# Chunked linear attention: both parts of the operands side by side in the state products, queries placed below the scores, and three gate products on rounded parts

## What was changed

In the state products the stationary operand now holds, for one head, 64 columns of rounded part and 64 of rest, and the moving operand 128 columns of rest and 128 of rounded part, taken from two places of one tensor; one matmul gives all four products in four quarters of the result. ScalarE moves one quarter and VectorE adds two others to it. States stand in partitions 0 to 63 of the tensor that also holds values in partitions 64 to 127 (and the other way round for the first chunk); queries are copied into the part of the score tensor that was zero for the other chunk, so that one matmul of 128 rows gives scores times values plus queries times state of one chunk. For tiles 5 to 7 the gate logarithms are split by VectorE, and the triangular sum is two fp32r matmuls instead of one float32 matmul. Decays and contributions are made head by head in partitions 64 to 127.

```diff
@@ -185,8 +185,11 @@
         ps = ctx.enter_context(nc.psum_tensor("ps", [P, 8, 512], F32))
-        w_raw, w_lo = split_in_place("w_raw", [P, RAW_SLOTS * UNIT + KEY_PAD])
-        w_hi = sb("w_hi", [P, HI_SLOTS * UNIT + KEY_PAD], F32R)
+        RAW_COLS, HI_COLS = RAW_SLOTS * UNIT + KEY_PAD, HI_SLOTS * UNIT + KEY_PAD
+        with ExitStack() as raw_only:
+            w_raw = sb("w_raw", [P, RAW_COLS], F32, raw_only)
+        w_parts = sb("w_parts", [P, RAW_COLS + HI_COLS], F32R)
+        w_lo, w_hi = w_parts[:, 0:RAW_COLS], w_parts[:, RAW_COLS:RAW_COLS + HI_COLS]
         consts = sb("consts", [P, C_TABLES])
         gains = sb("gains", [P, NGAIN])
         ones = sb("ones", [P, P])
...
@@ -470,10 +475,23 @@
             return ap.rearrange("p (b a c) -> p b a c", b=2, a=2)
-        def two_banks(bank):
-
-
-            return ps[:, bank:bank + 2, 0:2 * P].rearrange("p a (b c) -> p b a c", b=2)
+        def two_banks(bank, col=0, rows=slice(0, P)):
+
+
+            return ps[rows, bank:bank + 2, col:col + 2 * P].rearrange("p a (b c) -> p b a c", b=2)
+
+        def state_part(rows, bank, e):
+
+            return ps[rows, bank:bank + 2, :].rearrange("p b (a e c) -> p (b a) e c", a=2, e=2)[:, :, e, :]
+
+        def place_queries(g, turned, move):
+
+            for r in range(2):
+                for e in range(2):
+                    there, cols = slice((1 - e) * DK, (2 - e) * DK), slice(e * CHUNK, (e + 1) * CHUNK)
+                    dst = at[there, g * HEADS:(g + 1) * HEADS, cols].rearrange("p (b a) c -> p b a c", b=2)[:, :, r, :]
+                    last = move(dst, turned(r)[:, :, cols])
+            return last
         def xt_slot(n):
...
@@ -805,8 +823,19 @@
             copy(gla_t[:, 0:4, :], ps[:, 6, :].rearrange("p (b t) -> p b t", b=4))
             copy(gla_t[:, 4:8, :], ps[:, 7, :].rearrange("p (b t) -> p b t", b=4)).then_inc(gla_t_ready, 1)
-            act.wait_ge(proj_done, U_VG - U_Q + 1)
-            copy(v_own[:, 0:512], ps[:, 2, :], rstd[:, 0:1]).then_inc(v_ready, 1)
+            act.wait_ge(at_zeroed, 1)
+            act.wait_ge(gla_t_ready, 1)
+            place_queries(0, lambda r: gla_t[r * DK:(r + 1) * DK, 0:2, :], copy).then_inc(gla_q_ready, 1)
+
+            def values_of(g, bank):
+
+                act.wait_ge(proj_done, U_VG - U_Q + 1 + g)
+                for e in range(2):
+                    rows = slice(e * CHUNK, (e + 1) * CHUNK)
+                    last = copy(vs[rows, e, g * 512:(g + 1) * 512], ps[rows, bank, :], rstd[rows, 0:1])
+                last.then_inc(v_ready, 1)
+
+            values_of(0, 2)
             act.wait_ge(mem_loaded, 16)
             for kt in range(KT):
...
@@ -815,16 +844,11 @@
             def state_of(g, bank):
                 act.wait_ge(s_done, g + 1)
-                for r in range(2):
-                    rows = slice(r * DK, (r + 1) * DK)
-                    last = copy(state[rows, 0, 2 * g:2 * g + 2, :],
-                                ps[rows, bank, :].rearrange("p (b c) -> p b c", b=2)[:, :, r * DV:(r + 1) * DV])
-                last.then_inc(s_ready, 1)
-
-            state_of(0, 7)
+                copy(heads(vs[DK:P, 0, g * 512:(g + 1) * 512]), state_part(slice(0, DK), bank, 1)).then_inc(s_moved, 1)
+
+            state_of(0, 0)
             split_to(U_MK + 2)
-            act.wait_ge(proj_done, U_VG - U_Q + 2)
-            copy(v_own[:, 512:D], ps[:, 5, :], rstd[:, 0:1]).then_inc(v_ready, 1)
+            values_of(1, 5)
             state_of(1, 2)
             split_to(U_MK + 4)
...
@@ -1061,6 +1085,11 @@
                     dve.wait_ge(e_done, n - 2)
                 V.scalar_tensor_tensor(la_of(n) if n else la_own[:, :], ps[:, GATE_BANK, 0:GK_COLS], 0.0, ln_t[:, n % 2, :],
                                        ALU.min, ALU.subtract).then_inc(la_ready, 1)
+                if n > SPLIT_GATES:
+                    dve.wait_ge(la_ready, n + 1)
+                    dve.wait_ge(e_done, n - 1)
+                    chain.done(V.tensor_copy(la_parts[:, 0, :], la_of(n)))
+                    V.tensor_tensor(la_parts[:, 1, :], la_of(n), la_parts[:, 0, :].bitcast(F32), ALU.subtract).then_inc(la_split, 1)
             def gate_sum(n):
...
@@ -1228,43 +1258,56 @@
                     V.tensor_tensor(gate[:, :], gate[:, :], sig[:, :], ALU.mult).then_inc(swish_ready, 1)
                     lo_to(U_VR + 2)
+            dve.wait_ge(at_zeroed, 1)
             dve.wait_ge(ret_turned, 1)
             V.tensor_copy(ret_t[:, 0:4, :], ps[:, 0, :].rearrange("p (b t) -> p b t", b=4))
-            V.tensor_copy(ret_t[:, 4:6, :], ps[:, 1, 0:2 * P].rearrange("p (b t) -> p b t", b=2)).then_inc(ret_t_ready, 1)
-
-            dve.wait_ge(at_zeroed, 1)
+            place_queries(1, lambda r: ps[r * DK:(r + 1) * DK, 1, 0:2 * P].rearrange("p (b t) -> p b t", b=2), V.tensor_copy).then_inc(ret_t_ready, 1)
+
             dve.wait_ge(score_done, 1)
             def masked(c):
                 return mixer_table(c, P).bitcast(U32).unsqueeze(1).unsqueeze(1).broadcast_to([P, 2, 2, P])
-            def at_of(g):
-                return at[:, g * HEADS:(g + 1) * HEADS, :].rearrange("p (b a) c -> p b a c", b=2)
-
-            chain.done(V.copy_predicated(at_of(0), masked(C_CUM), two_banks(LOW_BANK)))
-            V.copy_predicated(at_of(0), masked(C_SUFC), two_banks(UP_BANK))
-            V.tensor_tensor(at_of(1), two_banks(RET_BANK), by_rows(mixer_table(C_DM, HEADS * P)), ALU.mult).then_inc(at_ready, 1)
+            def at_of(g, rows=slice(0, P)):
+                return at[rows, g * HEADS:(g + 1) * HEADS, :].rearrange("p (b a) c -> p b a c", b=2)
+
+            dve.wait_ge(gla_q_ready, 1)
+            chain.done(V.copy_predicated(at_of(0), masked(C_CUM), two_banks(SCORE_BANK)))
+            V.copy_predicated(at_of(0), masked(C_SUFC), two_banks(SCORE_BANK, 2 * P))
+            for e in range(2):
+                own = slice(e * CHUNK, (e + 1) * CHUNK)
+                last = V.tensor_tensor(at_of(1, own)[:, :, :, own], two_banks(RET_BANK, 0, own)[:, :, :, own],
+                                       by_rows(mixer_table(C_DM, HEADS * P)[own, :])[:, :, :, own], ALU.mult)
+            last.then_inc(at_ready, 1)
             for kt in range(KT):
                 dve.wait_ge(mem_hi_ready, kt + 1)
                 dve.wait_ge(mem_sq_ready, 1)
                 V.scalar_tensor_tensor(mem_lo[:, kt, :], mem_raw[:, kt, :], gains[:, G_MEM + kt:G_MEM + kt + 1],
                                        mem_hi[:, kt, :].bitcast(F32), ALU.mult, ALU.subtract).then_inc(mem_lo_ready, 1)
-            lo_to(U_MK + 2)
+
+            def first_state(g, bank):
+
+                whole = heads(vs[DK:P, 0, g * 512:(g + 1) * 512])
+                dve.wait_ge(s_moved, g + 1)
+                chain.done(V.tensor_tensor(whole, whole, state_part(slice(0, DK), bank, 0), ALU.add))
+                V.tensor_tensor(whole, whole, state_part(slice(DK, P), bank, 1), ALU.add).then_inc(s_ready, 1)
             def second_state(g, bank):
                 dve.wait_ge(contrib_done, g + 1)
                 dve.wait_ge(s_ready, g + 1)
-                for b in range(2):
-                    d = dec[:, b:b + 1] if g == 0 else consts[:, C_RDEC + b:C_RDEC + b + 1]
-                    for r in range(2):
-                        rows, c = slice(r * DK, (r + 1) * DK), b * 2 * DV + r * DV
-                        last = V.scalar_tensor_tensor(state[rows, 1, 2 * g + b, :], state[rows, 0, 2 * g + b, :], d[rows, :],
-                                                      ps[rows, bank, c:c + DV], ALU.mult, ALU.add)
+                for hd in range(HEADS):
+                    c = slice(g * 512 + hd * DV, g * 512 + (hd + 1) * DV)
+                    d = dec[:, hd:hd + 1] if g == 0 else consts[:, C_RDEC + hd:C_RDEC + hd + 1]
+                    last = V.scalar_tensor_tensor(vs[0:DK, 1, c], vs[DK:P, 0, c], d[DK:P, :], ps[DK:P, bank, hd * DV:(hd + 1) * DV],
+                                                  ALU.mult, ALU.add)
                 last.then_inc(s1_ready, 1)
-            second_state(0, 3)
+            first_state(0, 0)
+            lo_to(U_MK + 2)
+            second_state(0, 7)
+            first_state(1, 2)
             second_state(1, 4)
             lo_to(U_MK + 4)
...
@@ -1498,7 +1541,12 @@
                     pe.wait_ge(tables_loaded, 32)
                 pe.wait_ge(la_ready, n + 1)
                 dst = ps[:, GATE_BANK, 0:GK_COLS]
-                last = T.matmul(dst, mixer_table(C_SUF, P), la_of(n), start=True, stop=n == 1)
+                if n > SPLIT_GATES:
+                    pe.wait_ge(la_split, n - SPLIT_GATES)
+                    T.matmul(dst, later[:, :], la_parts[:, 0, :], start=True, stop=False)
+                    T.matmul(dst, later[:, :], la_parts[:, 1, :], start=False, stop=False)
+                else:
+                    last = T.matmul(dst, mixer_table(C_SUF, P), la_of(n), start=True, stop=n == 1)
                 if n > 1:
                     if n > 2:
```

(77 more changed lines are left out.)

## The program it belongs to

```python
def gla_group(q, k, v, g_lr, w_gate, b_gate):
    log_a = jax.nn.log_sigmoid((g_lr @ w_gate + b_gate).astype(jnp.float32)) / GLA_GATE_TAU
    ...
    attn = jnp.where(lower, a_lo, a_up)
    intra = jnp.einsum('bhnij,bhnjv->bhniv', attn, vc)
    contrib = jnp.einsum('bhnjk,bhnjv->bhnkv', kc * jnp.exp(b_last - bcum), vc)
    decay = jnp.moveaxis(jnp.exp(b_last[:, :, :, 0, :]), 2, 0)[..., None]
    s_prev = carry_states(decay, jnp.moveaxis(contrib, 2, 0))
    inter = jnp.einsum('bhnik,bhnkv->bhniv', qc * eb, s_prev)
    return from_chunks(intra + inter).astype(v.dtype)

def retention_group(q, k, v, cos, sin):
    ...
    inter = jnp.einsum('bhnik,bhnkv->bhniv', qc, s_prev) * q_dec[None, :, None, :, None]
    return from_chunks(intra + inter).astype(v.dtype)

def reference(x, mem, ...):
    h = x
    h = h + parallel_mixer(rmsnorm(h, ...), ...)
    h = h + cross_attention(rmsnorm(h, ...), rmsnorm(mem, ...), ...)
    h = h + squared_relu_mlp(rmsnorm(h, ...), ...)
    return rmsnorm(h, final_norm_g)
```

## Baseline

| quantity | value |
|---|---|
| time, median of 3 runs | 354.63 us (354.43 to 354.67) |
| the profiled execution's own time | 355.09 us |
| its span on the slowest core | 353.3 us (all cores 350.6 to 353.3) |
| granted TensorE clock | 0.994 to 0.999 |
| TensorE matmuls busy | 335.1 us (95%), 1868 instructions |
| VectorE, ScalarE busy | 255.0 us (72%), 231.2 us (65%) |
| TensorE idle before a matmul | 11.0 us for VectorE, all at the start; 0.3 us issue |
| chain that ended last | PE 94%, DMA 3%, ACT 1% |
| DMA | 79.42 MB, mean 225 GB/s |

### One profiled run, no edit

One profiled execution on the slowest core, in us unless ns is written; L12 is line 12 of the kernel. 1 busy time (PEld: TensorE's weight loads), 2 busy tenths in 40 slices (PEclk: granted clock), 3 DMA queues, 4 the chain that ended last, 5 costly groups with the idle time before them and its releaser, 6 DMA issues.

```text
span 353.3 us, 4834 instructions; the slowest of 8 cores (350.6 to 353.3 us)
## 1 busy us (share of the span) xinstructions
PE 335.1 (95%) x1868; PEld 285.8 (81%) x1868; DVE 255.0 (72%) x309; ACT 231.2 (65%) x328; POOL 9.7 (3%) x11
## 2 busy tenths in 40 slices
PE   1599999999999999999999999999999999999992
PEld 1599989997888888897998888887778888888881
DVE  1544899777779864666589658596897997887743
ACT  3568778876278624445678286756689977797713
POOL 0000000000000018000000000000000000000000
PEclk9999999999999999999999999999999999999997
DMA  7998995449630030747999979977999999999601
GB/s 158 300 333 287 295 299 170 119 135 278 188 114 1 1 104 17 182 138 180 259 310 296 307 249 267 314 240 204 308 329 334 330 330 336 344 333 333 211 0 59
DMA packets 13526, 79.42 MB, mean 225 GB/s; under 512 B 1632, under 2 KB 1856, under 8 KB 5440
## 3 DMA queue, kind: packets, MB, share of 16 engines
q1 hardware_dynamic: 13360, 79.10, 73.0%
q10 hardware_dynamic: 144, 0.02, 0.0%
HBM read 78.59 MB, written 0.52 MB: 224 GB/s over the span
## 4 chain that ended last, share of the span: by engine, by line
PE 94%; DMA 3%; ACT 1%; DVE 0%; SPq 0%; issue 0%; DVEq 0%; ACTq 0%
PE ps L1445 29%; PE ps L1447 28%; PE ps L1446 28%; PE ps L1609 3%; DMA w_raw<-wk_in 3%; PE ps L1666 1%; PE ps L1501 1%; PE ps L1670 1%; PE ps L1505 1%; PE ps L1489 1%; PE ps L1644 1%; PE ps L1657 0%; PE ps L1481 0%; SPq L550 0%; SPq L549 0%
## 5 line engine op out<-in xcount | busy, mean ns | idle before, releaser
L1018 DVE TENSOR_TENSOR w_raw_lo<-w_raw,w_hi 128x2048 fp32r<-128x2048 f32 x61 | 137.4, 2285 | 13.5 <-ACT w_hi L615 13.4
L615 ACT ACTIVATE w_hi<-w_raw 128x2048 fp32r<-128x2048 f32 x62 | 116.6, 1907 | 9.1 <-DMA w_raw<-w_in 9.0
L1445 PE MATMUL ps<-w_hi,a_hi 128*128 128x512 f32 (+1 forms) x232 | 92.5, 399 | 11.3 <-DVE w_raw_lo L1136 11.0
L1446 PE MATMUL ps<-w_raw_lo,a_hi 128*128 128x512 f32 (+1 forms) x232 | 90.5, 390 | 0.0
L1445 PEld LDWEIGHTS ps<-w_hi,a_hi 128*128 128x128 f32 x232 | 44.6, 192 | 21.7 <-issue 9.1
L1447 PE MATMUL ps<-w_hi,own_x_lo 128*128 128x512 f32 (+2 forms) x136 | 52.9, 389 | 0.0
L1446 PEld LDWEIGHTS ps<-w_raw_lo,a_hi 128*128 128x128 f32 x232 | 44.8, 193 | 8.3
L1447 PE MATMUL ps<-w_hi,a_lo 128*128 128x512 f32 x96 | 37.7, 393 | 0.0
L1445 PE MATMUL ps<-w_hi,xt_hi 128*128 128x272 f32 x112 | 33.8, 302 | 0.0
L1447 PE MATMUL ps<-w_hi,xt_raw_lo 128*128 128x272 f32 x112 | 31.9, 285 | 0.0
L1446 PE MATMUL ps<-w_raw_lo,xt_hi 128*128 128x272 f32 x112 | 31.9, 285 | 0.0
(11 more groups left out here) (217 smaller groups left out, 535.6 us busy)
## 6 DMA issues: line engine op xcount, KB each, us to landing
w_raw<-w_in SPq DMA_DIRECT2D x62, 1024.0 KB, 11.7
xt_raw<-xt_in SPq DMA_DIRECT2D x7, 512.0 KB, 6.5
xr_raw<-xr_in SPq DMA_DIRECT2D x7, 512.0 KB, 10.6
w_raw<-wk_in SPq DMA_DIRECT2D x3, 528.0 KB, 11.8
mem_raw<-mem_in SPq DMA_DIRECT2D x1, 1024.0 KB, 5.5
w_raw<-wk_in SPq DMA_DIRECT2D x2, 264.0 KB, 6.2
own_x<-xt_in SPq DMA_DIRECT2D x2, 256.0 KB, 5.0
h<-x_in SPq DMA_DIRECT2D x1, 512.0 KB, 11.7
```

The costliest lines, as they stand in the source:

```text
L615: return A.activation(dst, src, ACT.Copy, scale=scale)
L1018: V.tensor_tensor(lo_of(u), raw_of(u), hi_of(u).bitcast(F32), ALU.subtract).then_inc(w_lo_ready, 1)
L1445: T.matmul(dst, a_hi, b_hi, start=start, stop=False)
L1446: T.matmul(dst, a_hi, b_lo, start=False, stop=False)
```

## On the chip

Run time went down by 0.9%.

The changed kernel takes 351.57 us (351.45 to 352.0, 4 runs), the kernel before it 354.54 us beside it: a ratio of 0.991, 95% interval 0.9896 to 0.9924. It is 3.0 us faster, where 5.6 us was forecast; 351.57 us is at the upper end of the stated range. The profiled execution took 351.46 us.

A forecast was written before the change was run, and what follows sets the result against it. TensorE was taken to bound the kernel. Savings of 3.8 (states), 2.0 (outputs) and 0.6 us (gates), less 0.2 us, gave 6.2 us; less 0.6 us, 354.6 - 5.6 = 349.0 us, range 346.9 to 351.6 us.

The forecast's parts named there:

- TensorE bounds the kernel, so time removed from it reaches the end: Where the change acts: TensorE is always busy, VectorE is not; TensorE time removed reaches the end unless another unit becomes late.
- 96 state matmuls of 0.12 us become 64: 3.8 us: State products: 32 fewer matmuls of the same 256 columns, 0.119 us each, save 3.8 us.
- the forecast's strongest way to a slower kernel: States: two-piece moving operand does not stream, 0.28 us a matmul, 17.9 instead of 11.4 us; about 359 us; slower 0.04.
- The outputs save 2.0 us, between 0 and 2.8 us: Head outputs, 6.2 us before: halved products save 2.8 us, nothing if each keeps a fixed part; 2.0 us counted.
- The three gate products save 0.6 us, decays and contributions lose 0.2 us: Gate logarithms: three 0.43 us matmuls become two of 0.12 us each, 0.6 us saved; more decay and contribution instructions lose 0.2.
- 0.6 us off for VectorE, for the shorter cover and for the weight stream: Deduction of 0.6 us: VectorE's added work, less cover before head outputs are turned, weight stream may not follow wholly.

## Looking back

### Why the prediction was right in direction and half right in size

The change made the kernel 3.0 us faster (354.54 to 351.57 us, ratio 0.991). **The main cause: TensorE, which is busy nearly all the time, has less to do between the first state product and the norm of the memory keys, 27.6 us instead of 34.9 us on the fastest core; on the slowest it is 31.0 us, as a new wait and a lower clock behind it take 3.4 us back.** In a run in which ScalarE and VectorE split the weight unit that holds them up only after the first two memory keys, the stretch took 26.9 us on four cores at full clock. So without any wait 8.0 us are saved here (3.7 us in the states, 4.3 us in the outputs), and the slowest core loses 4.1 us of them. By spans of the slowest core the kernel went from 353.3 to 349.7 us: 3.9 us from this stretch and 0.1 us from the stretch before it, less a start that was 0.3 us later and 0.1 us behind it. That 351.57 us still lies inside the stated 346.9 to 351.6 us, by 0.03 us, is luck: two terms were off by more than 2 us each, with opposite signs.

- *TensorE bounds the kernel, so time removed from it reaches the end.* Right. After the stretch the rest takes 181.6 us on the slowest core of both kernels, so nothing was lost to the weight stream there; on the other cores the rest took up to 0.9 us longer.
- *96 state matmuls of 0.12 us become 64: 3.8 us.* Right. The two groups of states took 5.8 and 5.9 us, and now 3.94 and 4.05 us: 3.7 us. The moving operand made of two distant pieces, the forecast's strongest way to a slower kernel, costs nothing that shows: 0.123 us for one of 256 columns, where 0.119 us was counted.
- *The outputs save 2.0 us, between 0 and 2.8 us.* The term was too small: they went from 6.2 to 1.9 us, 4.3 us saved. Of the missing 2.3 us, 0.8 us were taken off in case each product keeps a fixed part. The other 1.5 us come from counting 0.21 us for each product of 128 columns, half of a 256-column one. The two products of a head use different halves of the array's columns (64 each), and 32 instructions took 1.90 us, 0.059 us each. That it is the alternation and not the narrow operand is supported by `contributions`, whose stationary operands are as narrow but all in one half: 8 instructions took 1.02 us (151.80 to 152.82), 0.13 us each. The Trainium skill, TensorEngine Tiling (Array Packing), section When to Use Tiling, gives a factor of 2 by column tiling for a stationary free size of 64; the trace agrees, with 0.059 against 0.13 us.
- *The three gate products save 0.6 us, decays and contributions lose 0.2 us.* Right for the products themselves: 0.43 us became 0.23 us for each of three tiles; the decay products went from 0.37 to 0.55 us, and the contributions stayed at 1.0 us a group. With float32 gate products put back, the tiles took 0.6 us more, so VectorE's conversions hid no cost. Yet the whole stretch ahead of the states became only 0.1 us shorter, not 0.4 us: from the own tile's first table product to the first state product it is 39.01 us on every core, 38.65 us before. The decays explain 0.18 us of this; the rest, and 0.2 us more over the tiles, were not traced to a cause.
- *0.6 us off for VectorE, for the shorter cover and for the weight stream.* This is the step that failed, a term of 0.6 us that measured 3.4 us on the slowest core against the fastest, and 4.1 us against the stretch without any wait. It looked at whether VectorE has room, and it has: it idled 1.96 us just then. What was missing is the order of its queue. The rest of the first memory key, which TensorE needs before the third, stands behind the split of a weight unit that can be loaded only when the second states release its slot. Before the change TensorE came to the third memory key 13.6 us after the second states had ended (155.3 to 168.9 us) and found the rest ready since 166.0 us; now it would come after 9.5 us (151.8 to 161.3), because the outputs in between take 1.9 instead of 6.2 us. Load (7.3 us), rounding (1.9 us), rest (2.3 us) and the key's own rest (0.4 us) take 11.9 us on a core whose unit comes late.

That the wait comes from this order, and that it costs time, was tested. With the split of that unit moved behind the first two memory keys and the first head group, no core waited for a memory key, and the kernel took 361.27 us where the changed one took 364.07 us on the same chip, one with a lower clock for all kernels. The runs of the two hardly touch (360.15 to 362.21 us, and 362.15 to 367.29 us), though their intervals against the kernel before overlap (0.9767 to 0.9854, and 0.9703 to 1.006). The same move in the kernel before gave 367.33 us beside 367.01 us, nothing. And 2.4 us of added, useless matmuls at the place of the wait left the changed kernel at 363.33 us, no slower than 364.07 us. That the wait is due to VectorE's two extra additions a group, the nearest rival, was not tested alone, but it does not fit an engine that stands idle for 1.96 us, waiting for the unit, just ahead of the delayed work.

What stays open is the clock. In the profiled execution of the changed kernel cores 1, 5 and 7 waited 2.5, 2.6 and 2.2 us, and their granted clock in the stretch right behind was 0.66, 0.68 and 0.74, in part at the lower of the two levels, 1.2 GHz; core 1 lost 1.0 us by it. Core 2 waited 2.0 us and kept 1.00. In a later execution on another chip three cores waited 1.9 to 2.2 us and kept 1.00 also. The lower clock was seen behind the longest waits only, but that the idle time made it was not shown: the chips of the later runs showed 0.81 at this place in cores that had not waited at all.

So two errors ran against each other: the outputs undersized by 2.3 us, and the loss undersized by 3.5 us (4.1 instead of 0.6 us). The stretch ahead of the states (0.3 us less saved than forecast) and the later start (0.3 us) did the rest. With neither wait nor low clock the slowest core would be at about 137.5 + 26.9 + 181.6 = 346.0 us of span (an estimate from the latest start of the states, core 2's, and the two stretches), 7.3 us below the kernel before. The kernel with the unit split later took 8.0 and 7.3 us less than the kernel before on the two other chips (359.03 beside 367.01 us, 361.27 beside 368.57 us), at a lower clock, which is in line with it.

### What to carry to other kernels

When a change shortens TensorE's work, list for each operand that it needs next what stands ahead of it in the queue of the engine that makes it, and by which event that is released: an engine with room to spare still comes late if its next instruction waits for a load. Here one such place took back 4.1 of 8.0 us on the slowest core and 0.7 us on the fastest, depending on when the load landed, so look at all cores, not at one. Small float32 products can be cheap once successive ones sit in different halves of the array's columns: 0.059 us an instruction here, against 0.13 us in one half.

### What the hardware showed that was not expected

- 32 float32 instructions of 128 columns with a 128x64 stationary operand took 1.90 us, 0.059 us each, in alternating halves of the array's columns; 8 of 128 columns with 64x64 operands in one half took 1.02 us, 0.13 us each.
- In the kernel before, small products of changing shape cost more than their columns: one of 128x128 on 128 columns took 0.42 us until the next began (161.22 to 161.64) with products of 64x64 on both sides of it, while two of 128x128 in a row took 0.36 us together (171.73 to 172.09). That the change of shape is the reason was not tested.
- The load of the same weight unit landed late on one core of each neighbouring pair: ScalarE waited for it 2.26 and 4.64 us on cores 0 and 1, 3.99 and 2.34 us on 2 and 3, 2.24 and 4.69 us on 4 and 5, 2.94 and 4.34 us on 6 and 7. The Trainium skill, HBM Reference, section Specifications (TRN2), says that the two cores of a domain share its bandwidth. An early and a late core in each pair would fit this, but no run here loaded one core alone, so that the sharing is the reason is not shown.
- On two chips the granted clock fell to 0.81 for stretches in cores that had been fully busy; the changed kernel took 364.07 us on such a chip, 12.5 us more than 351.57 us.
